# Filter head of a fused encoder-layer kernel: who splits the filter weights, and when the second sine layer's last half is done

**Profile.** One profiled execution on the slowest core, in us unless ns is written; L12 is line 12 of the kernel. 1 busy time (PEld: TensorE's weight loads), 2 busy tenths in 40 slices (PEclk: granted clock), 3 DMA queues, 4 the chain that ended last, 5 costly groups with the idle time before them and its releaser, 6 DMA issues.

```text
span 1197.7 us, 16778 instructions; the slowest of 8 cores (1181.2 to 1197.7 us)
## 1 busy us (share of the span) xinstructions
PE 1061.4 (89%) x5215; PEld 482.1 (40%) x5318; DVE 502.5 (42%) x669; ACT 585.1 (49%) x865; POOL 148.0 (12%) x135
## 2 busy tenths in 40 slices
PE   2588987879876788699999989999999999999997
PEld 0133443434332343344444444444444444444443
DVE  5799554449744688524434485501100210010011
ACT  3996754558834565322222378760264146206600
POOL 3499710000000001111111000000000000000000
PEclk9999998889989899889999999999999999999999
DMA  8349736639766697799875246661253244224301
GB/s 254 129 97 215 118 61 150 143 103 244 162 172 189 174 213 143 172 208 129 133 104 91 87 195 221 217 213 57 84 184 99 71 148 150 89 71 158 106 18 53
DMA packets 110712, 168.36 MB, mean 141 GB/s; under 512 B 23098, under 2 KB 72734, under 8 KB 109348
## 3 DMA queue, kind: packets, MB, share of 16 engines
q1 hardware_dynamic: 62276, 132.43, 33.9%
q0 software_dynamic: 48352, 34.87, 22.4%
HBM read 158.10 MB, written 54.53 MB: 178 GB/s over the span
## 4 chain that ended last, share of the span: by engine, by line
PE 69%; DVE 8%; issue 7%; ACT 7%; DMA 6%; POOL 2%; DVEq 0%; SPq 0%; ACTq 0%; POOLq 0%
PE ps L942 18%; PE ps L927 18%; PE ps L890 5%; PE ps L894 5%; DVE arena L1254 4%; PE ps L663 4%; PE ps L905 3%; DMA arena<-bd 3%; PE ps L884 2%; PE ps L880 2%; ACT arena L971 2%; DVE arena L1251 2%; POOL arena L501 2%; ACT arena L1106 1%; PE ps L677 1%
## 5 line engine op out<-in xcount | busy, mean ns | idle before, releaser
L927 PE MATMUL ps<-arena 128*128 128x512 bf16 x1003 | 224.0, 379 | 4.1 <-ACT arena L1204 1.8
L942 PE MATMUL ps<-arena 128*128 128x512 bf16 x1003 | 220.6, 379 | 1.1
L971 ACT ACTIVATE arena<-ps 128x512 bf16<-128x512 f32 (+2 forms) x208 | 131.0, 630 | 141.5 <-PE ps L890 88.3
L1251 DVE TENSOR_TENSOR arena<-ps,arena 128x1024 bf16<-128x1024 f32 (+2 forms) x144 | 132.8, 926 | 139.3 <-ACT arena L971 103.6
L1263 DVE RECIPROCAL stats<-stats 128x1 f32<-128x1 f32 (+1 forms) x50 | 8.1, 161 | 389.6 <-ACT stats L971 389.6
L942 PEld LDWEIGHTS ps<-arena 128*128 128x128 bf16 x1024 | 100.2, 98 | 120.8
L927 PEld LDWEIGHTS ps<-arena 128*128 128x128 bf16 x1024 | 99.4, 98 | 121.9 <-issue 4.8
L974 ACT ACTIVATE tabj<-ps 128x1024 bf16<-128x1024 f32 x32 | 32.8, 1024 | 210.8 <-PE ps L942 198.4
L971 ACT ACTIVATE ps<-ps 128x512 f32<-128x512 f32 x128 | 74.7, 583 | 47.2 <-PE ps L927 46.9
L501 POOL TENSOR_TENSOR arena<-arena 128x512 f32<-128x512 f32 x64 | 88.1, 1377 | 30.8 <-ACT arena L971 23.7
L1106 ACT COPY arena<-ps 128x1024 f32<-128x1024 f32 x64 | 65.0, 1015 | 44.1 <-PE ps L741 40.1
(11 more groups left out here) (151 smaller groups left out, 1264.5 us busy)
## 6 DMA issues: line engine op xcount, KB each, us to landing
arena<-wff_bf_scratch SPq DMA_DIRECT2D x64, 512.0 KB, 3.4
arena<-x SPq DMA_DIRECT2D x32, 512.0 KB, 12.5
dk<-arena SPq DMA_DIRECT2D x32, 256.0 KB, 5.2
wff_bf_scratch<-w_ff POOLq DMA_DIRECT2D x16, 512.0 KB, 9.9
dz<-arena SPq DMA_DIRECT2D x32, 256.0 KB, 2.7
arena<-dk SPq DMA_DIRECT2D x32, 256.0 KB, 6.9
arena<-dz SPq DMA_DIRECT2D x32, 256.0 KB, 5.1
bd<-arena SPq DMA_DIRECT2D x32, 256.0 KB, 4.8
```

The lines of the kernel that those rows point to most:

```text
L927: m = pe.matmul(psb(ff1_bank(tb, f)), w1b[n % 3][:, k, (f % 2) * 128:(f % 2) * 128 + 128], hnT[:, k, tb * 512:(tb + 1) * 512], start=(k == ...
L942: m = pe.matmul(psb(2 * s + half), fT[:, f, q * 128:(q + 1) * 128], wff2[:, f, half * 512:(half + 1) * 512], start=(f == 0), stop=(f == 31))
L971: return ac.activation(out=o, in_=in_, func=func, bias=bias, scale=scale)
L1251: return ve.tensor_tensor(out=o, in0=a, in1=b, op=op)
```

**Timings so far.**

| | us |
|---|---|
| median of 3 runs | 1199.04 (1196.91 to 1200.28) |
| the profiled execution | 1199.43 |
| its span on core 2, the slowest | 1197.7 |
| spans of the eight cores | 1181.2 to 1197.7 |
| TensorE, VectorE, ScalarE, GpSimd busy | 1061.4, 502.5, 585.1, 148.0 |
| granted TensorE clock, mean of the cores | 0.970 to 0.981 |

**Computes.**

```python
def hyena_filters(L, w1, b1, f1, w2, b2, f2, w3):
    ...
    h = jnp.sin(f1.astype(f32) * (feats @ w1.astype(f32) + b1.astype(f32)))
    h = jnp.sin(f2.astype(f32) * (h @ w2.astype(f32) + b2.astype(f32)))
    h = (h @ w3.astype(f32)).reshape(L, HYENA_ORDER, N_DIRS, B_WIDTH)
    ...
    h = h * (decay + DECAY_SHIFT)
    return h * lax.rsqrt(jnp.sum(h * h, axis=(0, 2), keepdims=True) + EPS)
```

**Change tried.**

- VectorE makes WH and then both subtractions (w3 - WH over 128x2048, w3 - WM over 64x2048) instead of GpSimd's two; ScalarE makes the copy of WH into WL and the cast to WM, between its sine blocks.
- hidden_in(0, 1) stands ahead of WH.
- hidden_split has three pieces: columns 0 to 511, 512 to 1023, and 1024 to 2047. The first is done in the head; the second in steps 1 and 2, two parts a step; the third in steps 3 to 6, one part a step. TensorE waits for them at steps 0, 8 and 16.
- hidden_out(1, 1), the last half of the second sine layer, is done in step 0, behind the scale. hidden_high(1) on ScalarE is done in step 3 instead of 1.
- SP loads deltaRow and the table behind the second tile of x.

```diff
+                if i == 1:
+                    sp.dma_start(out=deltaRow, in_=rowp_d[:, R_DELTA:R_DELTA + 512].partition_broadcast(128)
+                                 ).then_inc(filt_ld, 16)
+                    sp.dma_start(out=tabj[:, 0:896], in_=tabS_d.rearrange("p a b -> p (a b)")).then_inc(filt_ld, 16)
...
-            pl.wait_ge(w3_ld, 32)
-            pl.wait_ge(f_wa, 1)
-            pl.tensor_tensor(out=w3, in0=w3, in1=WH, op=ALU.subtract).then_inc(f_wp, 1)
-            pl.wait_ge(f_wm, 1)
-            pl.tensor_tensor(out=WL[0:64, :], in0=w3[0:64, :], in1=WM[0:64, :], op=ALU.subtract).then_inc(f_wp, 1)
...
-                if w % 16 == 0:
-                    pe.wait_ge(f_hs, 4 * (w // 16) + 4)
+                if w in (0, 8, 16):
+                    pe.wait_ge(f_hs, w // 2 + 4)
...
+            def filter_weights(part):
+                if part == 0:
+                    ac.wait_ge(f_wa, 1)
+                    ac.copy(out=WL[64:128, :], in_=WH[64:128, :]).then_inc(f_wa, 1)
+                else:
+                    ac.wait_ge(f_wp, 1)
+                    ac.copy(out=WM, in_=w3).then_inc(f_wm, 1)
...
-                for layer in range(2):
-                    for ch in range(2):
-                        hidden_layer(layer, ch)
+                hidden_layer(0, 0)
+                hidden_layer(0, 1)
+                filter_weights(0)
+                hidden_layer(1, 0)
+                filter_weights(1)
+                hidden_layer(1, 1)
                 hidden_high(0)
...
-                    if w == 1:
+                    if w == 3:
                         hidden_high(1)
...
-                    ve.tensor_copy(out=WL[64:128, :], in_=WH[64:128, :]).then_inc(f_wa, 1)
+                    tt(w3, w3, WH, ALU.subtract).then_inc(f_wp, 1)
                 else:
-                    ve.wait_ge(f_wp, 1)
-                    ve.tensor_copy(out=WM, in_=w3).then_inc(f_wm, 1)
-
-            def hidden_split(g, part):
-
-                c = slice(1024 * g, 1024 * g + 1024)
+                    ve.wait_ge(f_wm, 1)
+                    tt(WL[0:64, :], w3[0:64, :], WM[0:64, :], ALU.subtract).then_inc(f_wp, 1)
+
+            def hidden_split(t, part):
+
+                c = (slice(0, 512), slice(512, 1024), slice(1024, 2048))[t]
+                r2 = rH[64:128, 0:c.stop - c.start]
...
-                    if 1 <= w < 5:
-                        hidden_split(1, w - 1)
+                    if w == 0:
+                        hidden_out(1, 1)
+                    elif w < 3:
+                        hidden_split(1, 2 * w - 2)
+                        hidden_split(1, 2 * w - 1)
+                    elif w < 7:
+                        hidden_split(2, w - 3)
```

**After the run.** About level: a run takes 0.27% less time than it did.

| | before | after |
|---|---|---|
| median | 1198.15 us (20 runs) | 1195.84 us (20 runs) |
| ratio | | 0.9973, 95% interval 0.9961 to 0.9985 |
| profiled execution's span | 1197.7 (core 2) | 1195.6 (core 7) |
| mean span of the eight cores, profiled | 1188.4 | 1184.4 |

On the 1199.04 us that the prediction started from, the ratio is -3.2 us (-4.7 to -1.8), 1195.8; forecast were -4.8 and 1194.2, range 1191.5 to 1197.5. So the kernel got faster, by about 0.3%, which is just what one measurement can tell.

A forecast was written before the change was run, and what follows sets the result against it. TensorE is 69% of the chain, in the head waiting for VectorE; GpSimd's sums chain from 60.55. Head gain 6.6 less 0.94 (hidden_high) and 0.9 (collision) leaves 4.8: 1199.04 - 4.8 = 1194.2 us, range 1191.5 to 1197.5.

The forecast's parts named there:

- The head: Path up to TensorE's first filter product: product at 28.5 instead of 35.07, first square of h likewise 6.6 us earlier.
- the cast to WM: ScalarE's cast of 2048 columns in the head: about 1.95 us, done at 22.4, 0.9 before VectorE wants it.
- hidden_high(1): Copy of HM's second high half, moved from a ScalarE wait into its unbroken run at step 3: costs 0.94 us.
- The scale of step 1: VectorE's scale behind hidden_out(1,1), ready 0.5 us before ScalarE asks; a collision with GpSimd's first sum may lose up to 0.4.
- One collision in step 6: Split part on VectorE among GpSimd's chained sums in step 6: one more two-input operation costs one more collision, 0.9 us.
- 10.2 us over 13 steps: Time GpSimd's 26 sums lose to VectorE's x scales from 60.55 to 109.60: nearly one collision of 0.8 to 0.9 a step.
- It can hardly get much worse, nor does an earlier start make it better: Stretch of GpSimd's sums, already disturbed in nearly every step: no further loss or gain beyond step 6's 0.9 us.
- Rival (b): Sums of steps 12 to 18 take two or three more collisions, or step 1's scales come late: -2.5, 1196.5; chance 0.22.
- (c): Head: w3 lands later because x tiles stand right behind it; a delay of 1.5 gives 1195.7, no change; chance 0.07.
- (d): Stores of filter transform and z at 195 and 214 us collide longer, each growing by 4.2: slower, 1203; chance 0.06.
- faster by over 0.3%: Whole kernel measured below 1195.4 us, 0.3% or 3.6 us being what a measurement can tell: chance 0.64.
- the split's narrower width: Head: splitting 512 instead of 1024 columns takes 2.94 instead of 4.54 us, saving 1.6 ahead of the first product.

The follow-up runs named there:

- e3: Changed kernel with hidden_high(1) on ScalarE in step 13 instead of 3; ratio to the kernel before 0.9974 (0.9950 to 0.9997).
- e8: Changed kernel with hidden_high(1) in step 13 and the third piece's split parts in steps 3, 3, 4, 5; ratio to the kernel before 0.9959.
- f1: The changed kernel itself, measured again in a second set of runs beside three other kernels; ratio to the kernel before 0.9963 (0.9942 to 0.9983).
- e1: Kernel before with only the weights' parts made by VectorE and ScalarE as in the change; ratio 0.9971 (0.9950 to 0.9992).
- e2: Changed kernel with the weights' parts made as before, so only split, sine half, hidden_high and load order changed; ratio to the kernel before 1.0032.
- e7: Changed kernel with six more casts of w3 into WH ahead of the real one; ratio to the kernel before 1.0017 (1.0003 to 1.0030).
- f4: Changed kernel with the weights' parts made as before, the same kernel as e2, measured again; ratio to the kernel before 1.0015 (0.9997 to 1.0032).
- f3: Kernel before with only the weights' part of the change, as e1, measured again; ratio 0.9967 (0.9947 to 0.9986).
- e5: Kernel before with GpSimd's sums over 16 of each 512 columns; run once, time not read; projection 107.2 us behind the cast, before 107.0.

**Why the prediction was right, and where it was off.**

- **The head, forecast 6.6: right.** Counted from the cast, product and first square of h came 6.7 earlier. The terms held one by one: the long subtractions 2.28 (2.3), the cast to WM 1.88 (1.95), the short casts 0.41 (0.42). By the Trainium skill, "ScalarE: Activation LUTs", section "What ACT_TABLE_LOAD costs", an ACTIVATE with immediate scale and bias takes 186 ns and 0.833 ns an element. That makes an estimate of 1.89 us for 2048; the row is a CAST on the same engine and took 1.88, so the trace agrees. WM was done at 22.30, 0.78 ahead of the subtraction that wants it.
- **hidden_high(1), forecast 0.94: right**, 0.98 by e3.
- **The scale of step 1, up to 0.4 late: right in kind**, though the sum had it at nothing. hidden_out(1,1) took 3.14 instead of 2.20 beside GpSimd's first sum, and the table shows 1.10 lost between steps 2 and 4, of which hidden_high is 0.95; e8, without hidden_high there, still loses 0.15.
- **One collision in step 6, forecast 0.9: right in kind, mis-sized.** It is 0.56 on seven cores of the first profile and on five of f1's. The forecast took 0.8 to 0.9 for a collision, where its own 10.2 us over 13 steps make 0.78. With GpSimd's sums cut short the same subtraction takes 1.22 instead of 1.90. The Trainium skill, "SBUF — State Buffer", section "Who interferes with whom", says that a VectorE instruction with two SBUF inputs contends with a GpSimd one that reads SBUF; the trace agrees.
- **"It can hardly get much worse, nor does an earlier start make it better": wrong.** This is the step that failed. I took the stretch from step 7 to the projection as rigid, bound by GpSimd's sums. The gain there moves between 4.1 and 5.4 us in the mean: in the first profile the cores' projections lie 101.4 to 104.0 us behind the cast, before 106.9 to 107.2, while in e1 and e8 all cores agree within 0.1 (101.9 and 100.7). Rival (b) had the size of such a loss but the wrong bound: it counted only collisions. Core by core two things show beside the collision, and the prediction had neither.

*TensorE's granted clock.* The collision in step 6 puts a wait of 1.58 us in one piece ahead of TensorE's transposes of x (L572). All cores of the six profiles with that collision (after, e2, e3, e7, f1, f4) have it; within 1.5 us of step 8's exponential no core of the other eight waits longer than 0.13. Behind it the clock falls on 19 of these 48 cores (told by 512-column matmuls of 0.63 instead of 0.38 us between the exponentials of steps 8 and 10), and on none of the other 64. Core 1 of the first profile, then core 2, TensorE's rows and their windows (columns as in the earlier trace rows):

```profile
59.56 1.00 PE L572 MATMUL ps<-ident_sb,arena 128*128 128x128 bf16 x8 [1.58 <-DVE arena L1260]
60.36 0.63 PE L594 MATMUL ps<-arena 128*128 128x512 bf16 x1
...
60.00:62.00 2.00, 2.00 (x10) 0.50 0.37 133
```

```profile
59.33 0.61 PE L572 MATMUL ps<-ident_sb,arena 128*128 128x128 bf16 x8 [1.59 <-DVE arena L1260]
59.93 0.38 PE L594 MATMUL ps<-arena 128*128 128x512 bf16 x1
...
60.00:62.00 2.00, 2.00 (x10) 1.00 0.38 137
```

A granted clock of 0.50 is the lower of TensorE's two levels, 1.2 GHz. ScalarE's next eviction then waits for TensorE:

```profile
64.14 1.01 ACT L1027 CAST arena<-ps 128x1024 bf16<-128x1024 f32 x1 [1.29 <-PE ps L622]
```

These cores lose 1.8 to 1.9 at step 10 instead of 0.56. They are core 1 here and cores 0, 5 and 6 of f1, and they gain it back: at step 30 they stand at -5.2 to -5.4, the cores that neither clock nor store disturbed at -4.2 to -4.4. Which core's clock falls, and why such a core ends ahead, is not shown.

*The stores of dk.* Cores 0, 4 and 5 of the first profile wait 4.6, 6.1 and 2.6 us for them (core 1 waits 2.3, the others 0.3 or less) and end at -3.9, -3.8 and -2.6; f1's cores wait 0.9 at most. On core 5 TensorE is idle for 2.91 us meanwhile, and its matmuls then take 0.63 us too. So the mean of a profile depends on how many cores meet the one or the other.

- **A gap of 0.38 us** ahead of the second x square of step 1 was not in the sum; it takes 0.3 between steps 0 and 2.
- **Rivals (c) and (d):** the cast that waits for w3 starts at 12.02 in the mean, before 11.86, and 11.84 in f1: no delay that can be told. For (d), the two stores at 190 to 215 us were 12.10 and 8.69 long on core 7, before 10.96 and 11.25 on core 2: 20.8 us in sum against 22.2, so the pair did not grow.

```profile
193.20 12.10 DMA dk<-arena
...
213.30 8.69 DMA dz<-arena
```

- **The whole:** on a core that neither clock nor store disturbs, the terms give 6.7 - 0.3 - 1.1 - 0.56 = 4.7 at step 10; core 2 stands at 4.8 there, the forecast, and at 4.4 at step 30. That the sum agrees so well is in part luck: what it lacked (0.3 for the gap, 0.15 for the scale) was made up by a head 0.1 better and a collision 0.3 cheaper than forecast. In the mean of the cores it is 4.6; what followed took 0.5 in the first profile and gave 0.5 back in f1's (-4.29 at step 10, -4.77 at step 30). The forecast 4.8 lies just outside the interval of the first measurement (1.8 to 4.7) and inside that of the second. My chance of 0.64 for "faster by over 0.3%" met one ratio on each side of that bound.
- What the prediction had in its sum but did not say: the split's narrower width brings 1.6 and costs 0.94 and 0.9 later (its own figures), so nothing is left of it. e1, e2 and f3 show just that.

**What to carry to other kernels.**

When work is moved off a serial head into a pipeline, price it at its new place first, where it may take a wait that was free or block a shared port; here half of the change brought nothing, and moving four operations to other steps made the kernel 1.2 us (last exponential) to 2.6 us (mean span) faster. Move such pieces to steps in which their engine waits for another. And read the profile of every core: if cores that agreed before no longer do, look for what only some of them meet, here a wait for a store or a lower granted clock behind a longer wait of TensorE.

**What the runs showed of the hardware that was not expected.**

- Cutting the work of the engine in the chain (e5) made later steps slower than before by 1.15 us at step 20. It also issues DMAs earlier; that this is the reason is argued, not shown.
- A collision of VectorE with GpSimd can reach TensorE's clock. Behind the wait of 1.58 us that it makes, the granted clock fell on 19 of 48 cores (to 0.50 in the row above), 512-column matmuls took 0.63 us instead of 0.38, and ScalarE's step 10 came another 1.3 us later. On the other 29 the same wait left them at 0.38. By step 30 the cores with the lower clock had made up for it.
- A VectorE subtraction that depends on the cast ahead of it starts 0.5 us after it for the second pair of the split (L1322 to L1257 above 0.53, 0.51); the first pair, L1316 to L1257, is 0.1 apart (25.29 + 0.41 to 25.81). The cause is not known.
- The 0.38 us gap on ScalarE is on all eight cores, in every profile of a kernel with both parts of the change (also in the delayed one, e7, at the same distance behind the first square of h). With one part alone (e1, e2, f3, f4) it is 0.09, as before. Its cause is not known.
